# Reordering the end of the attention and the joint softmax, with the scaling of the outputs split between VectorE and GpSimd

### Which function is being tuned?

```python
h = rmsnorm(x, g_mix_pre); z = h @ w_in            # pool channels | q | k | v
a_pool = pool_mixer(u, w_pool_lin, pool_scale)     # 256 channels
# 3 head groups of 4 heads, head size 64: (window, dilation) = (128,1), (512,4), (2048,16)
s = where(valid, q k^T / 8 + alibi, -inf);  m = max(s);  p = exp(s - m);  den = sum(p)
o = (p @ v) / den;  lse = m + log(den)
alpha = softmax(stack(lse of the 3 groups), axis=0)
mix = concat([a_pool, o_g * alpha_g for the 3 groups]) @ w_out
x = x + rmsnorm(mix, g_mix_post)
```

### Which lines change?

The statistics of the joint softmax are gathered in two parts: the maxima and denominators of group 1 are turned during the input projection and turned back before the last steps, and only group 2's wait for the end. From step 19 on, the scores of a step go before the product with the values of the one three steps earlier, on PE and on DVE. More of the copies out of PSUM go to ACT. The weight and the activation part of an output unit are split apart (`outw`, `outx`), each with its own semaphore. After the softmax, DVE scales group 0 itself, in two halves; GpSimd scales groups 1 and 2, in halves of 128x1024, once the coefficients of these have come back. PE turns group 0's two halves between the steps of the coefficients' turn, and only then takes units 1 and 2; the four coefficient rows are copied by ACT alone, from four banks instead of two. Some turns of x for the second SwiGLU block come one unit later, and the last of its stores moves behind that block's first ACT work.

The core of the diff:

```diff
-OUT_NORM, OUT_TURN = (10, 12, 19, 20, 22), (12, 14, 20, 22)
+OUT_NORM, OUT_TURN = (10, 12, 19, 20, 22), (12, 15, 21, 22)
...
-    (18, "mid"): [("step", 15)], (18, "end"): [("step", 16)],
-    (19, "mid"): [("step", 17)], (19, "end"): [("step", 18)],
+    (18, "mid"): [("step", 15)], (18, "end"): [("stat", 12), ("step", 16)],
+    (19, "mid"): [("outw", 0), ("stat", 13), ("step", 17)], (19, "end"): [("stat", 14), ("step", 18)],
 }
-AFTER_IN = [("v", 12), ("v", 13), ("step", 19), ("v", 14), ("step", 20), ("v", 15), ("stat", 16), ("step", 21),
-            ("stat", 17), ("stat", 18), ("step", 22), ("stat", 19), ("pool", 20), ("pool", 21),
-            ("step", 23), ("pool", 22), ("pool", 23), ("step", 24), ("stat", 24), ("stat", 25), ("stat", 26), ("stat", 27),
-            ("step", 25), ("nat", 28), ("out", 0), ("step", 26)]
+AFTER_IN = [("stat", 15), ("v", 12), ("step", 19), ("v", 13), ("pool", 0), ("step", 20), ("v", 14), ("pool", 1),
+            ("step", 21), ("v", 15), ("pool", 2), ("pool", 3), ("step", 22), ("stat", 24), ("stat", 25), ("step", 23),
+            ("nat", 0), ("step", 24), ("stat", 27), ("stat", 28), ("step", 25), ("outx", 0), ("nat", 1), ("step", 26),
+            ("unit", 0)]
+SCORES_FIRST = 19
...
-TR_ON_ACT = [b % 2 == 0 and b != 12 for b in range(TR_POOL)] + [True] * 4 + [b % 2 == 0 for b in range(TR_STAT2, TR_NAT)]\
-    + [False] + [True, False, True, False] + [False] + [b % 2 == 0 for b in range(TR_O, TR_END)]
+TR_NAT, TR_ROWS, TR_COEF, TR_END = (26, 29), 30, 36, 47
+TURNED_IN = {2: (34, 35), 3: (37, 38), 4: (39, 40), 5: (41, 42), 6: (43, 44), 7: (45, 46)}
+TR_ON_DVE = (1, 3, 5, 7, 9, 11, 16, 21, 26, 28, 29, 35, 36, 38, 42, 46)
+TR_ON_ACT = [b not in TR_ON_DVE for b in range(TR_END)]
...
-        def scale_out(eng, g):
-            o = o_all[:, g * NT:(g + 1) * NT, :].rearrange("p n (h e) -> p (n h) e", e=HEAD)
-            c = coef[:, g * NT * HPG:(g + 1) * NT * HPG].rearrange("p (a o) -> p a o", o=1)
-            return eng.tensor_tensor(o, o, c.to_broadcast([P, NT * HPG, HEAD]), ALU.mult)
+        def scale_out(eng, g, w):
+            n = HPG // 2
+            o = o_all[:, g * NT:(g + 1) * NT, w * P:(w + 1) * P].rearrange("p t (h e) -> p t h e", e=HEAD)
+            c = coef[:, g * NT * HPG:(g + 1) * NT * HPG].rearrange("p (t h o) -> p t h o", h=HPG, o=1)
+            return eng.tensor_tensor(o, o, c[:, :, w * n:(w + 1) * n, :].to_broadcast([P, NT, n, HEAD]), ALU.mult)
...
             def first_steps(p):
                 silu_tail(p, X_T, 0)
+                if p:
+                    x_store(R_MIX + NT - 1)
+                    sq2(Q_FFN[1] + NT - 1, junk_f[:, :])
                 x_hi(Q_FFN[p] + HT, TURN2_BANK[0])
...
                 out_hi(1)
                 act.wait_ge(stat_step, STAT_EXP)
                 e = nat[:, 0, :, :].rearrange("p g n -> p (g n)")
                 act.activation(e, e, ACT.Exp).then_inc(stat_exp, 1)
-                for b in range(TR_ROWS, TR_COEF):
-                    if TR_ON_ACT[b]:
-                        copy_coef_rows(tr_copy, b)
+                hi_proj(OUT_U0 + 2)
+                for b in range(TR_ROWS, TR_ROWS + 4):
+                    copy_coef_rows(tr_copy, b)
                 copy_turned(2)
-                for l in range(3, OUT_UNITS):
+                out_x_hi(2)
+                copy_turned(3)
+                for l in range(4, OUT_UNITS):
+                    out_hi(l - 1)
                     copy_turned(l)
-                    out_hi(l - 1)
-            def out_hi(n):
...
-                    if OUT_EARLY <= n + 2 < 3 * OUT_UNITS:
-                        out_hi(n + 2)
                     for i in range(HT):
                         if n == OUT_TURN[i]:
                             x_hi(Q_FFN[1] + i, 6)
                             x_copy(Q_FFN[1] + i, 6)
+                    if OUT_EARLY <= n + 2 < 3 * OUT_UNITS:
+                        out_hi(n + 2)
...
+                        if SCORES_FIRST <= n < NTILES:
+                            maxima(n)
                         if 0 <= n - 3 < NTILES:
-                            dve.wait_ge(pv_done, n - 2)
-                            dve.tensor_copy(o_all[:, n - 3, :], ps[:, 6, 0:HPG * HEAD]).then_inc(o_done, 1)
-                        if n < NTILES:
+                            copy_values(n - 3)
+                        if n < SCORES_FIRST:
                             maxima(n)
...
+            def stats_back(k):
+                b = TR_NAT[k]
+                dve.wait_ge(tr_done, b + 1)
+                back = ps[:, TR_BANK[b], 0:2 * NT * HPG].rearrange("p (s n) -> p s n", s=2)
+                step(dve.tensor_copy(nat[:, 0, k + 1, :], back[:, 0, :]))
+                dve.tensor_copy(nat[:, 1, k + 1, :], back[:, 1, :]).then_inc(tr_dve, 1)
+            def first_stats():
+                dve.wait_ge(smax_done, NT)
                 step(dve.tensor_copy(nat[:, 0, 0, :], m_neg[:, 0:NT * HPG]))
                 dve.wait_ge(exp_done, NT)
                 step(dve.tensor_copy(nat[:, 1, 0, :], den[:, 0:NT * HPG]))
-                dve.wait_ge(tr_done, TR_NAT + 1)
-                back = ps[:, TR_BANK[TR_NAT], 0:4 * NT * HPG].rearrange("p (g s n) -> p g s n", g=2, s=2)
-                for t in (0, 1):
-                    a = dve.tensor_copy(nat[:, t, 1:3, :], back[:, :, t, :])
-                    step(a) if t == 0 else a.then_inc(tr_dve, 1)
-                tr_copied(dve, TR_NAT)
+                stats_back(0)
                 all_steps()
                 step(dve.tensor_tensor(m_all[:, :], nat[:, 0, 0, :], nat[:, 0, 1, :], ALU.min))
...
+            def last_stats():
+                stats_back(1)
                 all_steps()
                 step(dve.tensor_tensor(m_all[:, :], m_all[:, :], nat[:, 0, 2, :], ALU.min))
                 all_steps()
-                def each(ap):
-                    return ap.rearrange("p (o n) -> p o n", o=1).to_broadcast([P, NGROUP, NT * HPG])
                 step(dve.tensor_tensor(nat[:, 0, :, :], each(m_all[:, :]), nat[:, 0, :, :], ALU.subtract))
                 assert steps[0] == STAT_EXP
-                out_lo(1)
+            def joint_softmax():
                 dve.wait_ge(stat_exp, 1)
+                tr_copied(dve, TR_NAT[1])
...
                 dve.tensor_copy(coef[:, 0:NT * HPG], nat[:, 0, 0, :]).then_inc(coef_done, 1)
-                for b in range(TR_ROWS, TR_COEF):
-                    if not TR_ON_ACT[b]:
-                        copy_coef_rows(tr_copy, b)
+                dve.wait_ge(coef_done, 2)
+                scale_out(dve, 0, 0).then_inc(scaled, 1)
+                scale_out(dve, 0, 1).then_inc(scaled, 1)
+                out_lo(1)
+                out_w_lo(2)
+                copy_turned(2)
                 tr_copy(TR_COEF, coef[:, NT * HPG:], ps[:, TR_BANK[TR_COEF], 0:2 * NT * HPG])
-                copy_turned(2)
-                for l in range(3, OUT_UNITS):
-                    copy_turned(l)
-                    out_lo(l - 1)
+                out_x_lo(2)
+                copy_turned(3)
+                out_lo(3)
+                copy_turned(4)
+                out_lo(4)
+                copy_turned(5)
+                out_lo(5)
+                copy_turned(6)
+                out_lo(6)
+                copy_turned(7)
...
-            pool.wait_ge(coef_done, 2)
-            scale_out(pool, 0).then_inc(scaled, 1)
+            pool.wait_ge(scaled, 2)
             tr_copied(pool, TR_COEF)
-            scale_out(pool, 1).then_inc(scaled, 1)
-            scale_out(pool, 2).then_inc(scaled, 1)
+            for g in (1, 2):
+                for w in (0, 1):
+                    scale_out(pool, g, w).then_inc(scaled, 1)
...
-                g, s, c = 1 if b < TR_POOL else 2, b // 2 % 2, b % 2
-                pe.wait_ge(exp_done, (g + 1) * NT)
-                if b >= TR_STAT2:
-                    pe.wait_ge(smax_done, NTILES)
+                g, s, c = STAT_NO[b]
+                pe.wait_ge((smax_done, exp_done)[s], g * NT + 4 * (c + 1))
...
+                        if SCORES_FIRST <= n < NTILES:
+                            scores(n)
                         if 0 <= n - 3 < NTILES:
                             values(n - 3)
-                        if n < NTILES:
+                        if n < SCORES_FIRST:
                             scores(n)
...
             def project_out():
                 pe.wait_ge(pT_act, 2 * NT)
                 pe.wait_ge(pT_dve, NTILES)
-                for n in range(3 * OUT_UNITS):
-                    if n == 1:
-                        turn_coefficients()
-                        turn_outputs(2)
-                    if 1 <= n < OUT_UNITS - 2:
-                        turn_outputs(n + 2)
+                turn_coefficient_rows()
+                turn_outputs(2)
+                turn_coefficients_back()
+                turn_outputs(3)
+                for n in range(1, 3 * OUT_UNITS):
                     for i in range(HT):
                         if n == OUT_TURN[i]:
```

(154 more changed lines are left out.)

74 lines of the change are left out of this document (45 added, 29 removed).

### What did one profiled run look like?

How to read it: one execution, slowest core, us unless ns; L and a number is a source line. 1 busy time by engine, 2 the same in 40 slices (tenths; PEclk the granted TensorE clock), 3 DMA queues, 4 the chain that set the end, 5 groups by cost and what they waited for, 6 DMA issues and landing times. The chain is left out here.

```text
span 1734.6 us, 21678 instructions
## 1 busy us (share of the span) xinstructions
PE 1695.2 (98%) x7949; PEld 1403.1 (81%) x7949; DVE 1121.5 (65%) x1409; ACT 712.0 (41%) x1256; POOL 624.8 (36%) x488
## 2 busy tenths in 40 slices
PE   7999999999999999999999899999999999999997
PEld 6888888888888888887888687788888888888886
DVE  7866665655568784425556767877656566647877
ACT  6433233332444553424434456633333333344453
POOL 3365554543352111118010301446545444345112
PEclk9999999999999999999999899999999999999999
DMA  6232233233853455332110165322343233484362
GB/s 215 68 112 92 92 127 122 91 112 114 309 174 103 150 148 163 118 99 74 50 60 13 57 208 184 108 88 92 98 136 107 91 116 107 148 291 146 98 231 91
DMA packets 160985, 216.98 MB, mean 125 GB/s; under 512 B 12848, under 2 KB 99056, under 8 KB 160880
## 3 DMA queue, kind: packets, MB, share of 16 engines
q1 hardware_dynamic: 153136, 188.73, 34.2%
q10 hardware_dynamic: 6896, 24.19, 4.0%
q0 software_dynamic: 848, 2.69, 0.5%
HBM read 162.09 MB, written 52.95 MB: 124 GB/s over the span
## 5 line engine op out<-in xcount | busy, mean ns | idle before, releaser
L1998 PE MATMUL ps<-xg,ring 128*128 128x512 f32 x1120 | 436.3, 390 | 0.4 <-DVE uu L1258 0.4
L2000 PE MATMUL ps<-xg,ring 128*128 128x512 f32 x1120 | 435.8, 389 | 0.0
L1999 PE MATMUL ps<-xg,ring 128*128 128x512 f32 x1120 | 435.7, 389 | 0.0
L1998 PEld LDWEIGHTS ps<-xg,ring 128*128 128x128 f32 x1120 | 210.2, 188 | 44.6 <-issue 1.5
L1999 PEld LDWEIGHTS ps<-xg,ring 128*128 128x128 f32 x1120 | 210.2, 188 | 43.8
L2000 PEld LDWEIGHTS ps<-xg,ring 128*128 128x128 f32 x1120 | 210.2, 188 | 43.7
L2061 PE MATMUL ps<-ring 128*128 128x512 f32 x616 | 240.3, 390 | 0.8 <-DVE ring L1167 0.8
L2063 PE MATMUL ps<-ring 128*128 128x512 f32 x616 | 239.7, 389 | 0.0
L2062 PE MATMUL ps<-ring 128*128 128x512 f32 x616 | 239.7, 389 | 0.0
L685 ACT ACTIVATE ring<-t_sum 128x512 fp32r<-128x512 f32 x160 | 100.3, 630 | 276.8 <-PE ps L2000 168.4
L1174 DVE TENSOR_TENSOR ring<-raw,ring 128x1024 fp32r<-128x1024 f32 x64 | 82.2, 1284 | 142.5 <-ACT ring L714 128.5
(11 more groups left out here) (218 smaller groups left out, 2787.3 us busy)
## 6 DMA issues: line engine op xcount, KB each, us to landing
st_op<-hd_dram SPq DMA_DIRECT2D x154, 256.0 KB, 2.7
raw<-in_w_gate_dram SPq DMA_DIRECT2D x20, 1024.0 KB, 6.4
raw<-in_w_up_dram SPq DMA_DIRECT2D x20, 1024.0 KB, 5.4
raw<-in_w_in_dram SPq DMA_DIRECT2D x40, 512.0 KB, 3.9
hd_dram<-u_b SPq DMA_DIRECT2D x64, 256.0 KB, 6.3
wd<-in_w_down_dram SPq DMA_DIRECT2D x18, 768.0 KB, 7.2
hd_dram<-hst SPq DMA_DIRECT2D x48, 256.0 KB, 6.3
raw<-in_w_out_dram SPq DMA_DIRECT2D x24, 512.0 KB, 3.6
```

The source lines that it names most:

```text
L1998: pe.matmul(acc, hi[:, a, :], x_hi, start=(a == 0 and not more), stop=False, skip_group_check=more)
L1999: pe.matmul(acc, hi[:, a, :], x_lo, start=False, stop=False, skip_group_check=more)
L2000: mm = pe.matmul(acc, lo[:, a, :], x_hi, start=False, stop=(a == HALF_D - 1), skip_group_check=more)
```

### How fast was the old version?

| what | value |
|---|---|
| time, median of 3 runs (lowest to highest) | 1736.49 us (1735.12 to 1736.80) |
| time of the profiled execution | 1736.42 us |
| its span in the trace | 1734.6 us |
| PE busy | 1695.2 us, 98% |
| DVE busy | 1121.5 us, 65% |
| ACT busy | 712.0 us, 41% |
| POOL busy | 624.8 us, 36% |
| mean granted TensorE clock | 0.994 |

### What did the forecast say?

The prediction took PE to bound the kernel as long as it is fed, leaving only its gaps and low clock to win: 1736.5 - 4.0 - 2.5 - 0.5 - 0.5 = 1729.0 us, range 1724.5 to 1734.5 us.

### Did it help?

About level: a run takes 0.25% less time than it did.

The kernel after takes 1730.76 us (median of 10 runs, 1730.15 to 1733.41), the kernel before, run beside it, 1736.52 us (10 runs, 1734.11 to 1736.80). The ratio is 0.9975, with a 95% interval of 0.9966 to 0.9984: faster by 0.25%, which is 4.3 us by the ratio and 5.8 us by the medians. The forecast was 1729.0 us. The profiled executions have spans of 1734.6 and 1728.3 us.

A forecast was written before the change was run, and what follows sets the result against it.

The forecast's parts named there:

- PE sets the time, and only its gaps can be won: Attention's tail and first to third output unit: PE bounds when fed; only 3.9 and 4.4 us idle and low clock winnable.
- The wait of 2.84 us before unit 2: PE's largest gap: DVE's lo part of unit 2 took 3.84 us, standing until GpSimd's last scaling was over.
- the split (group 0 on VectorE, the rest in halves): Scaling after the softmax: unit 2 then needs nothing of GpSimd, and DVE stands at most half as long at a time.
- 4.0 us from this stage: First to third output unit: gain expected from splitting the scaling, out of 4.4 us of PE idle time.
- 0.5 us of clock: PE fed more evenly may be granted more than the mean clock of 0.84, worth perhaps 0.5 us.
- 2.5 us from the attention's tail: Earlier statistics, scores ahead of values and more copies on ACT should close about 2.5 of PE's 3.9 idle us.
- 0.5 us from the moved store: The moved store of x may take 0.5 us of PE's later 3.7 us wait.
- The strongest way to a slower kernel: Four GpSimd halves each stop DVE up to 1.8 us, output units wait: 4.4 us slower, 1740.9 us; slower by over 0.2%: 0.07.

### Why was the prediction right, and where it was wrong?

The forecast was 1729.0 us (range 1724.5 to 1734.5), faster than before; measured were 1730.76 us against 1736.52, ratio 0.9975 (0.9966 to 0.9984).

The gain lies in one stage: from the start of the first output unit (unit 0) to that of the fifth (unit 4) the kernel after is 6.9 us shorter (27.67 us before; 19.95 us and 0.8 us of a moved turn after). The main cause that an edit shows: VectorE makes the lo parts of output unit 2 (the rounded rests of its weights and its activations) earlier in its order, while PE still has turns and unit 1 to do, so PE no longer waits for one that GpSimd holds up. With these two instructions alone put back behind the copies of the turned outputs, in the kernel after, the stage was 2.6 us longer and the time rose to 1733.65 us. The ratio to the kernel before went from 0.9975 to 0.9990, so by the middle values more than half of the gain in time went, though the intervals overlap a little (0.9981 to 0.9984). The other 4.3 us of the stage in the traces are shorter handoffs between PE and the copying engines and less half clock, and no edit shows them in the times.

- **PE sets the time, and only its gaps can be won: right.** PE's busy time in the 26.6 us stretch rose from 22.20 to 25.97 us.
- **The wait of 2.84 us before unit 2, for a lo part held up by GpSimd's scaling, would go: right.** Unit 2 doesn't wait in the trace after. A lo part reads both its inputs from SBUF. Where one met GpSimd's scaling it took 1.7 to 3.8 us instead of 0.42 or 1.22, and VectorE's copies out of PSUM kept their 0.69 us. The Trainium skill states this rule ("SBUF — State Buffer", section "Who interferes with whom"): a VectorE instruction with two SBUF inputs contends with a GpSimd instruction that reads SBUF, and the one that comes second waits for the whole of the other. The traces agree: in the kernel before, the instruction of 0.42 us took 3.84 us and ended at 995.00 us, 0.3 us behind the end of GpSimd's last 128x2048 scaling at 994.73 us.
- **That this comes from the split (group 0 on VectorE, the rest in halves): wrong.** With the split alone put into the kernel before, the time was 1737.56 us, ratio 1.0012 (1.0002 to 1.0021), and PE still waited 2.03 us before unit 2. With all three groups on GpSimd in the kernel after it was 1730.39 us, ratio 0.9976, the same as with the split. Who scales group 0 is worth nothing that the times show; what an edit shows to be worth something is the order of VectorE's work against PE's. Whether halves are better than whole groups in the new order was not run.
- **4.0 us from this stage, and 0.5 us of clock: too small.** The trace has 6.9 us. Its parts: 2.84 us of the wait; 1.7 us since unit 2 ran at the half clock behind that wait (995.06 to 999.51 us, 4.45 us) and now takes 2.73 us; 1.9 us between units 0 and 1 (from 6.7 to 4.8 us); 0.8 us since unit 0 had the half clock for less of it (5.24 to 4.43 us); less 0.5 us of a new wait at unit 4. That sums to 6.7 us. The half clock behind the wait was taken for a trifle, and cost more than half as much as the wait. It can't be counted on, though: with the lo parts put back, PE waited 1.74 us before unit 2, and the unit ran at full clock behind it (2.86 us). And the 0.8 us are not of the change: unit 0, the same work in all, took from 2.84 to 5.24 us in the traces of eight kernels. Of the 1.9 us, the four banks of the coefficient rows are 0.75 us in the trace; with two banks alone the kernel took 1731.31 us, which the intervals don't tell from the kernel after.
- **2.5 us from the attention's tail: wrong, and the step that failed.** Unit 0 begins 1.3 us later than before. More copies on ScalarE were read off its busy share (21.01 of 36.40 us), which says nothing of when it comes to a copy. The copy of the last denominators of group 1 stands behind exponentials that wait for VectorE's maxima, and PE waits 3.98 us for its bank. With that copy on VectorE and the next turn in the other bank, both at once, the kernel took 1726.87 us, ratio 0.9949, 3.9 us less than the kernel after.
- **0.5 us from the moved store: no gain shown.** PE's later wait of 3.7 us, which the store was to shorten, went as hoped, but a turn of x moved one unit later made a new one of 3.6 us. With the turns of x and the store put back as they were the time was 1730.80 us, the same.
- **The strongest way to a slower kernel, each of the four GpSimd halves stopping VectorE once and PE with it: it stopped VectorE once and not four times, and PE not at all there.** One lo part was held for 1.7 us (2.13 us for a plain 0.42), that of unit 3, while PE had unit 2 to do. PE's waits for lo parts between the output units up to 1012 us fell from 3.6 to 0.9 us.

So the total came out 1.8 us beside the forecast because a stage sized too small by 2.4 us stood against a tail that lost 1.3 us instead of winning 2.5. Two errors of opposite sign nearly cancelled; that the number came so close is luck. The sum of it in the profiled pair: +1.3 up to unit 0, -6.9 to unit 4, -0.7 behind unit 8, -6.3 us in all.

### What carries over to other kernels?

When VectorE and GpSimd both read SBUF, don't ask first which engine is to do the work, but where in the order of VectorE the instructions stand that PE waits for next; put them ahead of what releases GpSimd, or far enough ahead of their use. Of the two, the second is what matters: here one of the two lo parts began only 0.24 us before GpSimd did. In the kernel with the denominators' copy on VectorE it began 0.26 us behind (at 981.78), took 1.94 us for a plain 0.42, and PE still didn't wait for it before unit 2 (at 984.00). Before moving a copy to an engine that is idle by its busy share, look at what stands ahead of it in that engine's order: a copy behind an instruction that waits on a chain inherits that wait, and hands it to whoever needs the bank. A wait of PE costs itself, and it can cost some half clock behind it: behind waits of 2.84 us (in the kernel before) and 2.03 us (with only the split of the scaling put into it) an output unit took 4.45 us, and behind one of 1.74 us it took 2.86 us. Size the first as sure and the second as a chance.

### What did the runs show of the hardware that was not expected?

The clock behind one and the same wait differs from trace to trace, and makes a spread of 2 us. Three kernels with the same instructions in the attention's tail all have PE's 4.0 us wait there, which ends between 951 and 952 us. Windows from 950 to 955 us, of the kernel after:

```profile
950.00:955.00 5.00, 3.85 (x23) 3.88 (x24) 1.86 (x5) 1.00 (x2) 0.00 (x0) 0.66 0.00 0
```

of the kernel with the lo parts of unit 2 put back late:

```profile
950.00:955.00 5.00, 3.97 (x19) 4.00 (x20) 1.67 (x4) 0.89 (x1) 0.00 (x0) 0.50 0.00 0
955.00:960.00 5.00, 5.00 (x34) 4.48 (x34) 3.15 (x11) 2.70 (x10) 0.00 (x0) 0.82 0.01 2
```

and of the kernel with all groups on GpSimd:

```profile
950.00:955.00 5.00, 3.28 (x29) 3.30 (x30) 2.54 (x7) 1.58 (x5) 0.00 (x0) 1.00 0.00 0
```

The third number from the end is the granted clock: 0.66, 0.50 and 1.00, so the half clock of 1.2 GHz held for a part of the stretch, for all of it and on into the next, and not at all. The pooling branch's small map, some 13 us behind the wait, then began at 964.15, 965.39 and 963.34 us. The second of these kernels had another spell before the first output unit, with a clock of 0.88 and 0.78 in the windows from 970 and from 975 us, and took 1.6 us more than the other two from that map to the unit, so the unit began at 977.65, 980.47 and 976.85 us. What brought this second spell isn't shown; PE had been busy for 5.00, 4.82 and 4.61 us of the three 5 us windows from 955 us. This fits the spread of the kernel after, whose runs lie at 1730.15 to 1731.05 us (seven) and 1733.23 to 1733.41 us (three); that each of the three had a longer spell isn't shown, as only one execution is profiled. The kernel with the denominators' copy on VectorE, which doesn't have the wait, kept 1.00 in all of its windows there and lay within 1725.88 to 1727.67 us, though in only four runs.

GpSimd took 1.91 to 2.90 us for each of its four 128x1024 scalings in the kernel after; VectorE took 1.18 us for one of the same size (2.36 us for two). That GpSimd's longer ones are those that waited for a lo part of VectorE's is inferred from the order, not shown. In the kernel before, its last two 128x2048 scalings took 3.63 and 4.69 us; the longer was begun at 990.03 us, beside a lo part of 1.22 us that VectorE began at 990.02.
